# The head of a transformer layer: last four own tiles transposed in float32, the first value product spread over the scale's weight stream, forget gates on rows without shift

### What does this kernel compute?

```python
mod = c_act @ w_ada[layer] + b_ada[layer]
shift1, scale1, gate1, shift2, scale2, gate2 = [m[:, None, :] for m in jnp.split(mod, 6, axis=-1)]
h = _layernorm(x) * (1.0 + scale1) + shift1        # x: (4, 2048, 2048) float32
mix = _token_mixer(h, w_in, ...)                   # one projection of 7168 columns, then two head groups
x = _layernorm(ALPHA * x + gate1 * mix, ln1_g, ln1_b)
h = _layernorm(x) * (1.0 + scale2) + shift2
x = _layernorm(ALPHA * x + gate2 * _swiglu(h, w_ffn_in, w_ffn_out), ln2_g, ln2_b)

# in _token_mixer
proj = h @ w_in
q_a, k_a, v_a, q_b, f_b, i_b, g_b = jnp.split(proj, splits, axis=-1)
o_a = _chunk_attention(heads_a(q_a), heads_a(k_a), heads_a(v_a), rel_bias)   # own chunk + 8 before
o_b = _hgrn2(heads_b(q_b), heads_b(f_b), heads_b(i_b), lower_bounds)         # gated recurrence
```

### Which lines change?

- Scale stream: the first group's value product (`I`, group 0, all eight past tiles) is cut along its contraction (`i_first`) and put between the scale's blocks; it accumulates in four banks of its own. Its weights are loaded ahead of the scale's block 8 instead of 12. The scale's row goes to DRAM and back as soon as the scale is whole.
- Forget gates: `F` of group 1 moves into the shift's stream, ahead of `F` of group 0, and `F` of groups 2 and 3 on the first four tiles also runs on rows without shift. ScalarE copies their results to SBUF (`f_keep`), and the tanh later reads that copy, with the shift's part as its bias (`shift_rows`, `f_rows`). Group 0 of the rows never gets its shift: ScalarE's `x_shifted` is gone. Weights of groups 2 and 3 get other places, and the weight loads another order.
- Last four own tiles (12 to 15): normalised in place by one ScalarE pass, transposed in float32 by 16 chunks of four tiles each (`own_chunk`), and scaled and shifted out of PSUM, even chunks by ScalarE, odd ones by VectorE (`own_turned`). Their `ln_a`, `ln_b` and bf16 transposes are gone; the first query product runs between the chunks. Queries' and past tiles' evictions that VectorE had go to ScalarE.
- VectorE's and ScalarE's orders and the row tiles' buffers and loads follow from that.

```diff
-SH_PARTS = ((0, 3), (3, 6), (6, 9)) + tuple((c, c + 1) for c in range(9, 16))
+SH_PARTS = ((0, 2), (2, 4), (4, 6), (6, 8), (8, 10)) + tuple((c, c + 1) for c in range(10, 16))
...
+    x_r40 = sb("xb9", RING + 40 * KB, [128, 2048], F32)
+    xrow.update({8: xb[3], 9: xb[6], 10: xb[7], 11: xb[0], 12: x_r40, 13: xb[0], 14: xb[2], 15: sb("xb10", RING + 8 * KB, [128, 2048], F32)})
     xq = [sb("xq0", OT, [128, 4, 2048], F32), sb("xq1", HT + 32 * KB, [128, 4, 2048], F32)]
     adaS = [sb("adaS%d" % i, (W + i * 4 * KB) if i < 6 else (RING + 32 * KB + (i - 6) * 4 * KB), [128, 16, 128], BF16) for i in range(10)]
     shb = sb("shb", W + 40 * KB, [128, 16, 128], BF16)
     S1bc = sb("S1bc", OT + 16 * KB, [128, 2048], F32)
-    SH1bc = sb("SH1bc", OT + 24 * KB, [128, 2048], F32)
+    SH1bc = sb("SH1bc", RING + 8 * KB, [128, 2048], F32)
+    f_raw = [None] + [sb("fraw%d" % (1 + i), o, [128, 4, 512], F32) for i, o in enumerate((OT, RING + 24 * KB, OT + 8 * KB))]
+    f2w = sb("f2w", OT + 8 * KB, [128, 16, 256], BF16)
+    q0w = sb("q0w", OT + 24 * KB, [128, 16, 256], BF16)
+    f_w = [slot8[4], slot8[5], f2w, slot8[5]]
...
             if gr < 2:
                 g.wait_ge(pe_mod.h, pe_mod.at("sc", 7 + 2 * gr))
             elif gr == 2:
-                g.wait_ge(pe_mod.h, pe_mod.at("I"))
+                g.wait_ge(a_h.h, a_h.at("s", 0, 15))
             elif gr == 3:
-                after("F", 1, 1, 1)
-            load(hf_in[gr], slot8[F_HALF[gr]], w_in, C_F + gr, gr)
+                g.wait_ge(pe_mod.h, pe_mod.at("F"))
+            load(hf_in[gr], f_w[gr], w_in, C_F + gr, gr)
...
         load_s(*range(4))
         g.wait_ge(x_in[5].h, x_in[5].at(5))
-        load_s(*range(4, 12))
+        load_s(*range(4, 8))
         load_hi(0)
-        load_s(*range(12, 16))
+        load_s(*range(8, 16))
         load_hi(1)
-        load_s(16, 17, 18)
+        load_s(16, 17)
         load_hi(2)
-        load_s(19, 20, 21)
+        load_s(18, 19, 20)
         load_hi(3)
+        load_s(21, 22, 23)
+        load_hf(1)
+        load_s(24, 25)
         load_hf(0)
-        load_s(*range(22, 28))
-        load_hf(1)
-        load_s(*range(28, 32))
+        load_s(26, 27, 28)
         load_hf(2)
+        load_s(29, 30, 31)
+        load_hf(3)
         load_k(0)
-        load_hf(3)
         load_v(0)
         load_q(0)
...
-        s.wait_ge(a_h.h, a_h.at("xc", 0, 14))
-        s.wait_ge(v_h.h, v_h.at("xc", 0, 15))
+        s.wait_ge(a_mod.h, a_mod.at("S"))
+        mod_out[0].inc(s.dma_start(out=mscr[16:32, :], in_=modT[0:16, :]), "sc", by=16)
+        s.wait_ge(mod_out[0].h, mod_out[0].at("sc"))
+        S1_in.inc(s.dma_start(out=S1bc[:], in_=mod_row(1)), "row", by=16)
+        s.wait_ge(pe_mod.h, pe_mod.at("sh", 9))
         x_load(8)
+        s.wait_ge(a_mod.h, a_mod.at("T1"))
+        mod_out[0].inc(s.dma_start(out=mscr[0:16, :], in_=modT[0:16, :]), "sh", by=16)
+        s.wait_ge(v_h.h, v_h.at("xc", 1, 15))
         x_load(9)
-        s.wait_ge(a_mod.h, a_mod.at("T1"))
-        mod_out[0].inc(s.dma_start(out=mscr[0:32, :], in_=modT[0:32, :]), "all", by=16)
-        s.wait_ge(mod_out[0].h, mod_out[0].at("all"))
-        S1_in.inc(s.dma_start(out=S1bc[:], in_=mod_row(1)), "row", by=16)
+        s.wait_ge(mod_out[0].h, mod_out[0].at("sh"))
         SH1_in.inc(s.dma_start(out=SH1bc[:], in_=mod_row(0)), "row", by=16)
-        s.wait_ge(v_h.h, v_h.at("xc", 1, 15))
         x_load(10)
+        s.wait_ge(a_ev.h, a_ev.at("tanh", 1, 1, 1))
         x_load(11)
-        s.wait_ge(v_ln.h, v_ln.at("b", 8))
+        s.wait_ge(pe_unit.h, pe_unit.at("F", 3, 1, 1))
         x_load(12)
-        s.wait_ge(v_ln.h, v_ln.at("b", 9))
+        s.wait_ge(v_ln.h, v_ln.at("b", 11))
         x_load(13)
-        s.wait_ge(pe_unit.h, pe_unit.at("F", 3, 1, 1))
         x_load(14)
...
+        def own_chunk(c):
+
+            if c < 2:
+                pe.wait_ge(a_h.h, a_h.at("x", 11, c))
+            else:
+                sem = v_h if c % 2 == 1 else a_h
+                pe.wait_ge(sem.h, sem.at("xc", 3, c - 2))
+            for T in range(12, 16):
+                once(a_norm, "x", T)
+                mm = pe.transpose(ps[5 + c % 2][:, (T % 4) * 128:(T % 4 + 1) * 128], xrow[T][:, c * 128:(c + 1) * 128], ident_f[:])
+            pe_tr.inc(mm, "xc", 3, c)
...
+        def f_rows(gr):
+
+            once(v_mod, "shc")
+            once(a_mod, "T1")
+            for hh in range(2):
+                for c in range(16):
+                    mm = pe.matmul(ps[7][:, 36 + 2 * gr + hh:37 + 2 * gr + hh], f_w[gr][:, c, hh * 128:(hh + 1) * 128], shc[:, c:c + 1], start=c == 0, stop=c == 15)
+            if gr == 3:
+                pe_mod.inc(mm, "F3")
+
+        def i_first(lo, hi):
+
+            once(hi_in[0], 0)
+            for T in range(8):
+                if lo == 0 and T % 2 == 0:
+                    sem, count = chunk_out(1, 12 + T // 2)
+                    pe.wait_ge(sem.h, count)
+                once(a_h if T < 4 else v_h, "s", T // 4, hi - 1)
+                for kc in range(lo, hi):
+                    mm = pe.matmul(ps[3 + T // 2][:, (T % 2) * 256:(T % 2 + 1) * 256], hT[T // 4][:, kc, (T % 4) * 128:(T % 4 + 1) * 128], slot8[0][:, kc, :],
+                                   start=kc == 0 and T % 2 == 0, stop=kc == 15, skip_group_check=True)
+                if hi == 16:
+                    pe_unit.inc(mm, "I", 0, T)
 
         mods("sc", 0, 4)
         for c in range(16):
             x_chunk(0, c, *range(4))
         for c in range(16):
             x_chunk(1, c, *range(4, 8))
-        for lo, hi in SC_PARTS[1:]:
-            mods("sc", lo, hi)
+        mods("sc", 4, 8)
+        i_first(0, 4)
+        i_first(4, 8)
+        mods("sc", 8, 12)
+        i_first(8, 12)
+        mods("sc", 12, 14)
+        mods("sc", 14, 15)
+        i_first(12, 14)
+        mods("sc", 15, 16)
+        i_first(14, 15)
+        pe.wait_ge(v_mod.h, v_mod.at("sc", 15))
+        pe_tr.inc(pe.transpose(ps[7][0:16, 128:256], modfm[:, 16:32], ident_f[:]), "modS")
+        i_first(15, 16)
...
-        for T in range(8):
-            unit("I", 0, T)
-        for T in range(8):
+        for T in range(4):
+            unit("I", 1, T)
+        mods("sh", 0, 2)
+        for T in range(4, 8):
             unit("I", 1, T)
         for T in range(4):
             unit("I", 2, T)
-        mods("sh", 0, 3)
+        mods("sh", 2, 4)
         for T in range(4, 8):
             unit("I", 2, T)
         for T in range(4):
             unit("I", 3, T)
-        mods("sh", 3, 6)
+        mods("sh", 4, 6)
         for T in range(4, 8):
             unit("I", 3, T)
+        mods("sh", 6, 8)
+        unit("F", 1, 0, 0)
+        unit("F", 1, 0, 1)
+        mods("sh", 8, 10)
+        unit("F", 1, 1, 0)
+        unit("F", 1, 1, 1)
         unit("F", 0, 0, 0)
         unit("F", 0, 0, 1)
-        mods("sh", 6, 9)
+        mods("sh", 10, 11)
         unit("F", 0, 1, 0)
         unit("F", 0, 1, 1)
-        mods("sh", 9, 10)
-        shift_rows(0, 9)
-        for c in range(10, 16):
+        shift_rows(0, 10)
+        for c in range(11, 16):
             mods("sh", c, c + 1)
             shift_rows(c - 1, c)
         shift_rows(15, 16)
 
         pe.wait_ge(v_mod.h, v_mod.at("sh", 15))
-        pe_tr.inc(pe.transpose(ps[7][0:32, 128:256], modfm[:, 0:32], ident_f[:]), "mod1")
-        unit("F", 1, 0, 0)
-        unit("F", 1, 0, 1)
-        unit("F", 1, 1, 0)
+        pe_tr.inc(pe.transpose(ps[7][0:16, 128:256], modfm[:, 0:16], ident_f[:]), "mod1")
+        unit("F", 2, 0, 0)
+        unit("F", 2, 0, 1)
+        unit("F", 2, 1, 0)
+        f_rows(2)
+        unit("F", 2, 1, 1)
+        unit("F", 3, 0, 0)
         k_tr(0, 0)
-        unit("F", 1, 1, 1)
+        unit("F", 3, 0, 1)
         k_ds(0, 0)
         k_tr(0, 1)
-        unit("F", 2, 0, 0)
+        f_rows(3)
+        unit("F", 3, 1, 0)
         k_ds(0, 1)
-        unit("F", 2, 0, 1)
-        unit("F", 2, 1, 0)
-        k_tr(1, 0)
-        unit("F", 2, 1, 1)
-        unit("F", 3, 0, 0)
-        k_ds(1, 0)
-        k_tr(1, 1)
         ln_tr(8)
-        unit("F", 3, 0, 1)
-        k_ds(1, 1)
-        unit("F", 3, 1, 0)
         unit("F", 3, 1, 1)
-        k_tr(2, 0)
         unit("K", 0, 1, 0)
-        k_ds(2, 0)
-        k_tr(2, 1)
         ln_tr(9)
         unit("K", 0, 1, 1)
-        k_ds(2, 1)
         unit("V", 0, 4)
         unit("V", 0, 5)
         ln_tr(10)
         unit("V", 0, 6)
         unit("V", 0, 7)
+        k_tr(1, 0)
+        unit("V", 0, 8)
+        unit("V", 0, 9)
+        k_ds(1, 0)
+        k_tr(1, 1)
         ln_tr(11)
+        unit("V", 0, 10)
+        k_ds(1, 1)
+        unit("V", 0, 11)
         unit("K", 0, 2, 0)
+        k_tr(2, 0)
         unit("K", 0, 2, 1)
-        for T in range(8, 12):
-            unit("V", 0, T)
-        ln_tr(12)
-        unit("Q", 0, 0, 0)
-        ln_tr(13)
-        unit("Q", 0, 0, 1)
-        ln_tr(14)
-        ln_tr(15)
-        unit("K", 0, 3, 0)
-        unit("K", 0, 3, 1)
+        k_ds(2, 0)
+        k_tr(2, 1)
```

(206 more changed lines are left out.)

86 lines of the change are left out of this document (40 added, 46 removed).

### Where does the old version spend its time?

One profiled execution on the slowest core, in us unless ns is written; L12 is line 12 of the kernel. 1 busy time (PEld: TensorE's weight loads), 2 busy tenths in 40 slices (PEclk: granted clock), 3 DMA queues, 4 the chain that ended last, 5 costly groups with the idle time before them and its releaser, 6 DMA issues.

```text
span 1941.8 us, 33469 instructions; the slowest of 8 cores (1925.7 to 1941.8 us)
## 1 busy us (share of the span) xinstructions
PE 1807.9 (93%) x12300; PEld 1017.9 (52%) x12476; DVE 908.3 (47%) x1544; ACT 621.1 (32%) x1276; POOL 177.7 (9%) x330
## 2 busy tenths in 40 slices
PE   2499888999999999998989999999999999999997
PEld 2486465666675565663458444444444444444443
DVE  3404695888888656655886223131310000113067
ACT  3425544666667556661354000000000000000000
POOL 1101001010110111010000110001000000000000
PEclk9698999999999999999999999999999999999999
DMA  9998928586752696649891966767455447776566
GB/s 241 170 149 154 206 66 159 81 138 109 137 89 44 98 165 97 101 87 212 231 194 60 147 99 109 111 100 116 67 101 87 73 67 129 161 143 130 110 191 212
DMA packets 67423, 249.44 MB, mean 128 GB/s; under 512 B 8032, under 2 KB 8512, under 8 KB 61888
## 3 DMA queue, kind: packets, MB, share of 16 engines
q0 software_dynamic: 46080, 167.79, 54.3%
q1 hardware_dynamic: 21184, 79.50, 13.1%
HBM read 391.91 MB, written 23.12 MB: 214 GB/s over the span
## 4 chain that ended last, share of the span: by engine, by line
PE 79%; DMA 9%; DVE 5%; issue 4%; ACT 3%; SPq 0%; DVEq 0%; POOL 0%; ACTq 0%; POOLq 0%
PE pp_S L1366 15%; PE pp_ps L1366 15%; PE pp_ps L864 10%; PE pp_ps L860 8%; PE pp_S L1380 4%; PE pp_H L1380 4%; PE pp_S L860 3%; PE pp_ps L1380 3%; PE pp_ps L1276 2%; PE pp_S L1276 2%; PE pp_S L864 2%; PE pp_H L1084 2%; PE pp_S L1072 2%; DMA sb_x1p<-xs 2%; DMA sb_rb<-zscr 1%
## 5 line engine op out<-in xcount | busy, mean ns | idle before, releaser
L1366 PE MATMUL pp_S<-sb_h2T,sb_half 128*128 128x512 bf16 (+1 forms) x1511 | 312.1, 362 | 6.4 <-DMA sb_half<-w_f 5.0
L1366 PE MATMUL pp_ps<-sb_h2T,sb_half 128*128 128x512 bf16 (+1 forms) x1509 | 311.9, 362 | 5.1 <-DVE sb_ztmp L2347 3.7
L860 PE MATMUL pp_ps<-sb_hT,sb_half 128*128 128x512 bf16 x991 | 231.6, 382 | 6.1 <-ACT sb_hth L1424 2.4
L1366 PEld LDWEIGHTS pp_S<-sb_h2T,sb_half 128*128 128x128 bf16 x1536 | 150.9, 98 | 159.8 <-issue 5.3
L1366 PEld LDWEIGHTS pp_ps<-sb_h2T,sb_half 128*128 128x128 bf16 x1536 | 150.6, 98 | 157.6 <-issue 3.8
L864 PE MATMUL pp_ps<-sb_half,sb_hT 128*128 128x256 bf16 x1424 | 171.5, 276 | 1.3 <-ACT sb_hT L1424 1.3
L860 PEld LDWEIGHTS pp_ps<-sb_hT,sb_half 128*128 128x128 bf16 x1024 | 96.8, 99 | 108.9 <-issue 8.3
L864 PEld LDWEIGHTS pp_ps<-sb_half,sb_hT 128*128 128x128 bf16 x1424 | 138.0, 99 | 18.5 <-issue 1.3
L2396 DVE TENSOR_TENSOR sb_actT<-sb_sgb,pp_S 128x512 bf16<-128x512 f32 (+1 forms) x48 | 30.8, 642 | 230.9 <-PE pp_S L1366 230.8
L2396 DVE TENSOR_TENSOR sb_actT<-sb_sgb,pp_ps 128x512 bf16<-128x512 f32 (+1 forms) x48 | 30.8, 642 | 227.7 <-PE pp_ps L1366 221.5
L1380 PE MATMUL pp_S<-sb_ringE,sb_actT 128*128 128x512 bf16 x520 | 129.0, 379 | 0.7
(11 more groups left out here) (234 smaller groups left out, 2383.8 us busy)
## 6 DMA issues: line engine op xcount, KB each, us to landing
sb_half<-w_f POOLq DMA_DIRECT2D x88, 512.0 KB, 13.1
sb_half<-w_in POOLq DMA_DIRECT2D x64, 512.0 KB, 18.9
sb_ringE<-w_f POOLq DMA_DIRECT2D x44, 512.0 KB, 9.8
sb_adaS<-w_ada POOLq DMA_DIRECT2D x32, 512.0 KB, 16.5
sb_xb<-xs SPq DMA_DIRECT2D x16, 1024.0 KB, 22.6
sb_slot<-w_ada POOLq DMA_DIRECT2D x32, 512.0 KB, 13.1
sb_slot<-w_o POOLq DMA_DIRECT2D x20, 512.0 KB, 20.4
sb_adaR<-w_adam POOLq DMA_DIRECT2D x16, 512.0 KB, 10.4
```

The source lines that it names most:

```text
L860: mm = pe.matmul(bank, w[:, kc, c0:c0 + 128], hT[tg][:, kc, :], start=kc == 0, stop=kc == 15)
L1366: mm = pe.matmul(ps[b_ + part][:, 0:hi - lo], slot8[2 * i + part][:, kc, c0:c0 + 128], h2T[:, kc, lo:hi], start=kc == 0, stop=kc == 15)
```

### How fast was the old version?

| | us |
|---|---|
| time, median of 3 (1940.53 to 1943.35) | 1940.54 |
| profiled execution, its own time | 1943.29 |
| its span, slowest core (cores: 1925.7 to 1941.8) | 1941.8 |
| TensorE matmul busy | 1807.9 (93%) |
| VectorE busy | 908.3 (47%) |
| ScalarE busy | 621.1 (32%) |

### Did it help?

New time over old: 1.0043, so close to no change.

The changed kernel is slower, by some 0.4%: 1951.49 us (median of 6, one of them at 2014.1 us) against 1943.39 us for the kernel before on the same chip, ratio 1.0043 with a 95% interval of 1.0027 to 1.0058. Its five undisturbed executions have a median of 1949.7 us (6.3 us more) and a mean of 1951.1 us, against a mean of 1942.8 us (8.3 us more). The forecast was 1927 us.

The account below looks back on a forecast made before the run. TensorE was taken as bound by the scale's weight stream, then its own products, then VectorE's passes over the own tiles. The terms, 12 + 6 + 5 - 7 - 3 = 13 us saved, gave 1927 us, range 1917 to 1938.

Parts of the forecast that it names:

- The scale's stream: Before the attention: TensorE's 16.7 us standing for scale blocks gets filled with the first group's value products, 12 us saved.
- The forget gates: Before the attention: the 5.1 us wait for the last gate's weights and the slow product behind it mostly go, 6 us.
- The own tiles: Near 250 to 300 us, where TensorE waited for VectorE: four of eight pairs of passes leave VectorE, perhaps 5 us saved.
- 7 us of TensorE work: Counted against the gain: float32 transposes and the extra shift columns cost TensorE about 7 us.
- 3 us of order: Counted against the gain: earlier row loads and the shift's broadcast stand ahead of the state's steps on VectorE, perhaps 3 us.
- the relief of VectorE: Own tiles: 19 us of passes leave VectorE against eight evictions of about 0.6 us, shortening 250 to 300 us by perhaps 5 us.
- Stream and gates: Before the attention: the savings forecast for the scale's stream, 12 us, and for the forget gates, 6 us.
- the sum: The forecast's total over the kernel: 12 + 6 + 5 - 7 - 3 = 13 us saved.
- The prediction's own counter case: Shift's row or a row tile lands late, state steps wait, own chunks start late: 20 us lost, 1948 us; slower 0.07.

### Why was the prediction wrong?

The prediction was 13 us faster; the kernel became 6 to 8 us slower on the first chip (ratio 1.0043, interval 1.0027 to 1.0058) and 4.6 us slower over the undisturbed executions on another.

**The main cause** is the own tiles' part: tiles 12 to 15 normalised by ScalarE and transposed in float32, four at a time. With that part alone undone, and all else of the change left in, the kernel took 0.9959 of the time before (0.9944 to 0.9974), 8.2 us less, and the attention started at 313.0 us on the mean of the cores, against 324.0 to 328.2 us with the whole change and 323.2 us before. The part costs some 12 us (from +3.6 to -8.0 us in the mean span of undisturbed cores, each against the kernel before on its own chip), more than the rest wins. The size is less sure than the sign: the two numbers are from two chips, and with the units and loads behind these tiles in their old order the same step is 5 us (from -0.8 to -5.9 us, again two chips).

**The scale's stream** (forecast: 12 us) was nearly right. The waits for scale blocks, 16.7 us, went away; the second group's value product started at 97.96 us, where before the first group's had ended at 108.8 us: 10.9 us. It was less than it could be, since these weights landed 2.24 us after TensorE was ready.

**The forget gates** (forecast: 6 us) gave far less. At the start of the first keys behind them the head was ahead by 242.14 - 227.43 = 14.7 us, but three transposes and two state products that the kernel before had done by then were still to come, about 3.1 us. So the lead was about 11.6 us, 0.7 us more than at the value product; the shift's two extra column products (0.8 us each) are in that. The 5.1 us wait for the last gate's weights was gone. But one gate product at a low clock stayed (6.21 us for one unit at 190.88 us, against 3.6), and the shift's stream gave back about 4 us: TensorE left it at 188.9 us with four gate units more behind it (13.8 us) than the kernel before had at 182.1 us, a lead of 7.0 us, after waits of 2.3 us for value and gate weights that the kernel before did not have there.

**The own tiles** (forecast: 5 us won, 7 us of TensorE work and 3 us of order against it) are the step that failed. After the first own group's keys, with the same values and row tiles behind them, TensorE stood at 264.8 us, against 283.9 us before: 19 us ahead, of which about 2 us were state steps still to come. From there to the next values the kernel took until 298.56 us, while the kernel before had put the same tiles and two query units behind it at 298.3 us. All of the lead was gone in this one stretch: 34 us for what took 14.

The first error was what the relief of VectorE could be worth there. VectorE was full before (22.4 of 25 us from 250 to 275 us), and the forecast said that TensorE waited for its passes near 250 to 300 us. TensorE's timeline of the kernel before, with the transposes of tiles 10 and 11, and then of 12 to 15:

```profile
257.98 1.78 PE L931 MATMUL pp_H<-sb_ident_b,sb_hrow 128*128 128x128 bf16 x16 [2.15 <-DVE sb_hrow L2033]
...
265.51 1.05 PE L931 MATMUL pp_H<-sb_ident_b,sb_hrow 128*128 128x128 bf16 x16 [1.34 <-DVE sb_hrow L2033]
...
283.87 1.06 PE L931 MATMUL pp_H<-sb_ident_b,sb_hrow 128*128 128x128 bf16 x16
...
288.22 1.06 PE L931 MATMUL pp_H<-sb_ident_b,sb_hrow 128*128 128x128 bf16 x16
...
292.57 1.06 PE L931 MATMUL pp_H<-sb_ident_b,sb_hrow 128*128 128x128 bf16 x16
295.27 0.61 PE L931 MATMUL pp_H<-sb_ident_b,sb_hrow 128*128 128x128 bf16 x8 [1.64 <-ACT sb_hT L1424]
```

The two waits for VectorE's rows, 3.5 us in all, stood at tiles 10 and 11, which keep VectorE's passes. The four tiles that were moved went through without waiting for VectorE; only the last one waited, 1.9 us in two waits, for ScalarE.

The second error was in the new path. The forecast counted 19 us of VectorE's passes as relief, but they were replaced by a chain over two engines: VectorE's statistics, ScalarE's reciprocal root, VectorE's mean, ScalarE's 2.08 us pass for each tile, and the chunk, which needs all four tiles. ScalarE, 7.8 of 25 us busy from 250 to 275 us before, was 21.7 us busy after, and its fixed order put two table loads, the tanh and the logarithm of the last gates (267.5 to 275.8 us) between tiles 13 and 14. TensorE waited 7.8 and 2.6 us for tiles 14 and 15; and VectorE, the engine that was to be relieved, was busy 9.7 of 25 us from 275 to 300 us and waited itself. On the old path a tile goes through alone: with that path back, the first own tile was transposed at 265.65 us and the first query unit ran at 266.5 us, while VectorE was still at work on the next ones.

The two traces account for most of the 19 us between 34 and 14: 10.4 us are the waits for tiles 14 and 15; 4.8 us are state steps that the kernel before had behind it (2.2 us) and a wait for VectorE's copy ahead of them (2.6 us); and the float32 transposes took 8 x 0.88 = 7.0 us where the four bf16 ones took 4 x 0.89 = 3.6 us. With the shift's columns (1.6 us) this makes 5.0 us of extra TensorE work, where the forecast had 7. The 3 us of order were not measured apart. The granted clock, 0.80 from 275 to 300 us where it had been 1.00, is not the chunks' alone: with the own tiles' part undone it was 0.80 there too.

An edit of the changed kernel bounds the waits. With tiles 14 and 15 normalised ahead of the tanh, the wait fell from 10.4 to 4.6 us and the first full chunk came 5.7 us earlier, but the moved work stretched the chunks by 2.7 us, so that the mean span fell by only 3.6 us. What each of the remaining parts (the need for all four tiles at once, ScalarE's load, the longer transposes) is worth in the time was not measured.

**The rest won less than its terms.** Stream and gates were to give 18 us, less the shift's columns and the 3 us of order; with the own tiles' part undone the kernel won 8.0 us. TensorE then came to tile 12 at 265.65 us, 18.2 us earlier than before, and ran into the old path's own limit: it waited 5.0 us for VectorE's rows and 3.4 us for ScalarE's evictions, and reached the last values only 10.5 us ahead of the kernel before (not counting the 6.9 us of keys that the change moves behind them). So neither path of these four tiles could take the lead that the head brought.

**The order behind the tiles** was not in the sum at all, and cost about 4 us beside the own chunks. The keys of the last own group had moved behind the values, and the next head group's weights wait for keys and queries. With order and loads put back, the attention's stage took 331.6 us instead of 333.8 to 334.6 us, as before the change (332.0), and it started about 3 us earlier. With the own tiles' part undone as well, the old order shortened the stage by the same 3 us, but the time did not fall (5.9 us under the kernel before, against 8.0 us with the changed order, on two chips). Why it helps only in one of the two cases is open.

The prediction's own counter case, that the own chunks start late because they need all four tiles, at 20 us lost and 1948 us, named the right place and nearly the time. Its mechanism was another: it had the row tiles or the shift's row landing late. The statistics of tiles 14 and 15 ran without a wait for their loads; it was ScalarE that came late, so the nearness of the time is luck. The chances gave a slower kernel 7%, without pricing ScalarE in that stretch.

The Trainium skill, page "ScalarE: Activation LUTs", section "What ACT_TABLE_LOAD costs", gives about 1990 ns for a pass over 2048 columns whose bias is a pointer operand; the passes here, with two pointer operands, took 2083 ns, which agrees roughly. It also gives about 2.66 us for a switch of sets, a load of 1283 ns and a drain of about 1380 ns. The trace shows the load (1.28 us) but no such drain: the load at 271.19 us ends at 272.47 and the next function starts at 272.49 us. The measurement decides; each of these two loads cost 1.3 us here.

### What carries over to other kernels?

A full engine is worth relieving only where the bottleneck waits for it: look for those waits at the very items that are to be moved. When work leaves the busiest engine of a stretch, write down the new chain of engines for the first item that the bottleneck waits for, and add up the receiving engine's whole list in that stretch, with its fixed order, before counting the relief. A step that needs four tiles at once starts when the last is ready, so it gives up what a tile-by-tile path hides. And when units are reordered, look at which weight loads are keyed to their end: the next stage pays for them.

### What did the runs show beyond that?

A wait costs more than its length: behind the 10.4 us of standing the granted clock was 0.80 over 275 to 300 us, and a value unit whose matmuls take 1.91 us in a full stretch took 2.95 us at 304.71 us, behind a wait of 2.0 us. With the own tiles' part undone, where TensorE waited 3.4 and 5.0 us in that stretch, the clock was 0.80 as well, though it had been 1.00 from 250 to 275 us. The low clock also shows where the scale's stream was before the change (two value units in 6.33 us against 3.66 us); with the first value product spread over that stream the granted clock from 75 to 100 us rose from 0.55 to 0.93.
